# Reordered attention-loop steps and separate gate and up weight loads in a two-layer encoder kernel

**Profiler page.** One profiled execution on the slowest core, in us unless ns is written; L12 is line 12 of the kernel. 1 busy time (PEld: TensorE's weight loads), 2 busy tenths in 40 slices (PEclk: granted clock), 3 DMA queues, 4 the chain that ended last, 5 costly groups with the idle time before them and its releaser, 6 DMA issues.

```text
span 1299.7 us, 15960 instructions
## 1 busy us (share of the span) xinstructions
PE 1245.8 (96%) x5860; PEld 814.2 (63%) x5860; DVE 546.8 (42%) x837; ACT 415.2 (32%) x808; POOL 232.7 (18%) x246
## 2 busy tenths in 40 slices
PE   4999999999999999999999999899999899999996
PEld 4976567888874444444588666688888634444443
DVE  4447653342452233333463565434342513333335
ACT  4426663221222222222252467422221222222223
POOL 1343640000102111100324446100010111111000
PEclk9999999999998999999999999999999899999999
DMA  9503003334437999999913300133351599999991
GB/s 298 179 21 97 1 1 118 92 97 146 162 153 287 421 418 419 420 420 423 354 27 112 84 15 1 65 97 98 98 223 54 199 391 420 420 418 420 419 409 73
DMA packets 110521, 278.46 MB, mean 214 GB/s; under 512 B 12240, under 2 KB 74192, under 8 KB 102256
## 3 DMA queue, kind: packets, MB, share of 16 engines
q1 hardware_dynamic: 102752, 259.01, 52.2%
q0 software_dynamic: 6400, 13.74, 3.1%
q10 hardware_dynamic: 1296, 4.72, 0.9%
HBM read 279.52 MB, written 8.40 MB: 222 GB/s over the span
## 4 chain that ended last, share of the span: by engine, by line
PE 88%; DVE 4%; DMA 3%; ACT 2%; DVEq 1%; ACTq 1%; issue 1%; POOL 0%; SPq 0%
PE bank L1197 82%; PE bank L1463 2%; DMA ring<-w_gate_up 2%; PE bank L1332 2%; ACT arena L789 1%; DMA ring<-w_in 1%; DVE arena L873 1%; PE bank L1212 1%; DVE small L1023 1%; PE bank L1510 1%; ACTq L792 1%; PE bank L1395 0%; DVE small L1021 0%; PE bank L1257 0%; DVEq L1022 0%
## 5 line engine op out<-in xcount | busy, mean ns | idle before, releaser
L1197 PE MATMUL bank<-arena 128*64 128x512 f32 (+4 forms) x1410 | 319.2, 518 | 4.7 <-ACTq L755 1.9
L1197 PEld LDWEIGHTS bank<-arena 128*64 128x64 f32 (+2 forms) x1410 | 140.9, 151 | 157.2 <-issue 132.7
L1197 PE MATMUL bank<-ring,arena 128*64 128x512 f32 (+1 forms) x800 | 187.2, 599 | 0.8 <-DMA ring<-w_gate_up 0.4
L1197 PE MATMUL bank<-y_parts,chosen 128*128 128x512 f32 x512 | 134.0, 405 | 0.2
L1197 PEld LDWEIGHTS bank<-ring,arena 128*64 128x64 f32 (+1 forms) x800 | 59.9, 140 | 113.9 <-issue 112.3
L1143 DVE TENSOR_TENSOR x<-x,bank 128x512 f32<-128x512 f32 x128 | 88.0, 687 | 59.0 <-PE bank L1197 58.8
L1197 PEld LDWEIGHTS bank<-y_parts,chosen 128*128 128x128 f32 x512 | 91.2, 188 | 22.7 <-issue 3.5
L1197 PE MATMUL bank<-hT_gate_low,w_chunk_high 128*128 128x512 f32 x256 | 101.4, 396 | 2.1 <-DVE hT_gate_low L1037 2.1
L1197 PE MATMUL bank<-hT_gate_high,w_chunk_low 128*128 128x512 f32 x256 | 101.1, 395 | 0.0
L1197 PE MATMUL bank<-hT_gate_high,w_chunk_high 128*128 128x512 f32 x256 | 101.1, 395 | 0.0
L1164 DVE TENSOR_TENSOR arena<-arena,bank 128x256 f32<-128x256 f32 x32 | 13.5, 421 | 203.6 <-ACT arena L841 203.6
(11 more groups left out here) (205 smaller groups left out, 1917.2 us busy)
## 6 DMA issues: line engine op xcount, KB each, us to landing
ring<-w_gate_up SPq DMA_DIRECT2D x32, 2048.0 KB, 17.7
arena<-w_gate_up SPq DMA_DIRECT2D x32, 2048.0 KB, 18.2
ring<-w_down SPq DMA_DIRECT2D x32, 1024.0 KB, 16.8
arena<-w_down SPq DMA_DIRECT2D x32, 1024.0 KB, 17.8
ring<-w_in SPq DMA_DIRECT2D x36, 512.0 KB, 6.1
arena<-w_out SPq DMA_DIRECT2D x8, 1024.0 KB, 6.3
ring<-w_in SPq DMA_DIRECT2D x4, 1024.0 KB, 12.7
ring<-w_oa SPq DMA_DIRECT2D x16, 256.0 KB, 2.9
```

Source lines behind the costliest of these rows:

```text
L1197: return pe.matmul(out, lhsT, rhs, start=first, stop=last)
```

**Old kernel.**

- median of 3 runs: 1301.64 us (1301.5 to 1301.86)
- profiled execution, its own time: 1301.5 us
- span of its profile: 1299.7 us
- busy TensorE / VectorE / ScalarE / GpSimd: 1245.8 / 546.8 / 415.2 / 232.7 us
- mean granted TensorE clock: 0.986 of full speed
- bytes moved by DMA: 278.46 MB

**Reference program.**

```python
# D_MODEL 1024, 8 MLA heads, 8 window heads (2 KV heads), 32 experts of width 256, top 2 of the best group
h = rms_norm(x, ln_mix)
z = h @ w_in                      # c_q 384 | c_kv 256 | k_rope 32 | q_b 512 | k_b 128 | v_b 128 | g_a 1024 | g_b 1024
q  = (rms_norm(c_q, ln_cq) @ w_uq)            # MLA queries, 64 + 32 rotary per head
kv = (rms_norm(c_kv, ln_ckv) @ w_ukv)         # MLA keys and values
y_a = mla_attention(q, kv, rope(k_rope)) @ w_oa
y_b = window_attention(q_b, k_b, v_b, sink, bias) @ w_ob   # |q-k| <= 128
x = x + (sigmoid(g_a) * y_a + sigmoid(g_b) * y_b) @ w_out
h = rms_norm(x, ln_ffn)
# router: top 1 of 4 groups, then top 2 of its 8 experts, weights from the softmaxes
x = x + sum(weight_e * ((silu(h @ w_gate[e]) * (h @ w_up[e])) @ w_down[e]) for e in picked)
```

**Modification.** Five things are changed. (1) ScalarE's copies of the projections 0 to 5 go from before the exponentials of iterations 2 to 7 to behind them, and the copies of values 2 and 3 from before the exponentials of iteration 1 to behind them. (2) Projection 10 goes from behind the scores of head 13 to before them, on TensorE and in the copies, and projection 11 from behind the scores of head 14 to behind those of head 13. (3) `gate_product(0, 0)` goes behind the transposes of head 15, `gate_product(0, 1)` behind the last value product; `hT_gate_low` is computed one iteration earlier, and the gate product waits for both of its halves. (4) `token_logits` of one chunk goes behind the next addition to `x`, and one of two filler matmul blocks behind `slot_weights`. (5) The gate and up weights are two arrays and two loads of 1 MB (8 KB in a partition) in the place of one of 2 MB (16 KB in a partition).

```diff
-        PROJ_AFTER = {2: 0, 3: 1, 4: 2, 5: 3, 6: 4, 7: 5, 9: 6, 10: 7, 11: 8, 12: 9, 13: 10, 14: 11}
+        PROJ_BEFORE = {13: 10}
+        PROJ_AFTER = {2: 0, 3: 1, 4: 2, 5: 3, 6: 4, 7: 5, 9: 6, 10: 7, 11: 8, 12: 9, 13: 11}
...
                 def load_gate_up(e, s):
-                    src = w_gate_up[bass.ds(l, 1), bass.ds(e, 1)].rearrange("a b p n -> (a b p) n")
-                    sp.dma_start(slot[s][:, 0:4096], src).then_inc(gate_up_in[s], 16)
+                    for m, w in enumerate((w_gate, w_up)):
+                        src = w[bass.ds(l, 1), bass.ds(e, 1)].rearrange("a b (p k) f -> (a b p) (k f)", k=KD)
+                        sp.dma_start(slot[s][:, 2048 * m:2048 * (m + 1)], src).then_inc(gate_up_in[s], 16)
...
# ScalarE, attention loop
+                    if n in PROJ_BEFORE:
+                        proj_copy(PROJ_BEFORE[n])
                     if n == 0:
                         value_copy(0)
-                    if n == 1:
-                        value_copy(2)
-                        value_copy(3)
-                    if n in PROJ_AFTER and n < H:
-                        proj_copy(PROJ_AFTER[n])
                     if n < HEADS:
                         act.wait_ge(negmax_ready, l * HEADS + n + 1)
...
                         act.drain().then_inc(exp_done, 1)
-                    if n in PROJ_AFTER and n >= H:
+                    if n in PROJ_AFTER:
                         proj_copy(PROJ_AFTER[n])
                     if n == 0:
                         value_copy(1)
+                    if n == 1:
+                        value_copy(2)
+                        value_copy(3)
...
# VectorE, attention loop
+                    if n in PROJ_BEFORE:
+                        proj_copy(PROJ_BEFORE[n])
                     if n < HEADS:
                         dve.wait_ge(scores_ps, l * HEADS + n + 1)
...
-                    if n in (HEADS - 1, HEADS):
+                    if n in (HEADS - 2, HEADS - 1):
-                        i = n - HEADS + 1
+                        i = n - HEADS + 2
...
# VectorE, output projection
-                        token_logits(l, c - 1)
                     dve.wait_ge(out_ps, l * 8 + o + 1)
                     dve.tensor_tensor(x[:, c, n * 512:(n + 1) * 512], x[:, c, n * 512:(n + 1) * 512], bank[o][:, :], ALU.add).then_inc(x_mixed, 1)
+                    if n == 1 and c >= 1:
+                        token_logits(l, c - 1)
...
# TensorE, attention loop
-                        if j == 0 and m == 0 and k % 4 == 0:
-                            pe.wait_ge(hT_gate_low, l * 2 + 1 + k // 4)
...
                 for n in range(HEADS + 3):
-                    if n == HEADS + 1:
-
-                        pe.wait_ge(chunk0_low, l * 3 + 3)
-                        pe.wait_ge(exp_done, l * HEADS + HEADS)
-                        gate_product(0, 0)
-                    if n == HEADS + 2:
-                        gate_product(0, 1)
...
                         m.then_inc(probT_ps, 1)
+                    if n == HEADS + 1:
+
+                        pe.wait_ge(hT_gate_low, l * 2 + 2)
+                        pe.wait_ge(chunk0_low, l * 3 + 3)
+                        pe.wait_ge(exp_done, l * HEADS + HEADS)
+                        gate_product(0, 0)
+                    if n == HEADS + 2:
+                        gate_product(0, 1)
+                    if n in PROJ_BEFORE:
+                        project(PROJ_BEFORE[n])
...
# TensorE, experts
-                        pe.wait_ge(gate_up_in[2 * n + e], seen * (16 * GROUPS) + (16 * i + 16))
+                        pe.wait_ge(gate_up_in[2 * n + e], seen * (32 * GROUPS) + (32 * i + 32))
...
-                    warm(2)
+                    warm(1)
                     slot_weights(seen)
+                    warm(1)
```

More of the change, by code:

```diff
@@ L91, in encoder_kernel @@
 def encoder_kernel(nc, x_prompt, x_sample, rel_bias, w_in, ln_cq, ln_ckv, w_uq, w_ukv, w_oa,
-                   sink, w_ob, w_out, w_gr, b_gr, w_er, b_er, w_gate_up, w_down, gains, ffn_gain,
+                   sink, w_ob, w_out, w_gr, b_gr, w_er, b_er, w_gate, w_up, w_down, gains, ffn_gain,
                    c_square, c_rope, c_bucket, c_outside, y_prompt, y_sample):
@@ L1559 @@
 _INS = ["x_prompt", "x_sample", "rel_bias", "w_in", "ln_cq", "ln_ckv", "w_uq", "w_ukv", "w_oa", "sink",
-        "w_ob", "w_out", "w_gr", "b_gr", "w_er", "b_er"]
+        "w_ob", "w_out", "w_gr", "b_gr", "w_er", "b_er", "w_gate", "w_up", "w_down"]
 def kernel(**inputs):
@@ L1568 @@
     arrays = {n: np.ascontiguousarray(inputs[n]) for n in _INS}
-    both = [inputs[n].reshape(L, NE, KD, P, F).swapaxes(2, 3).reshape(L, NE, P, KD * F) for n in ("w_gate", "w_up")]
-    arrays["w_gate_up"] = np.ascontiguousarray(np.concatenate(both, 3))
-    arrays["w_down"] = np.ascontiguousarray(inputs["w_down"])
     arrays["gains"] = np.concatenate([np.stack([inputs["ln_mix"][l], inputs["ln_ffn"][l]]) for l in range(L)] + [inputs["ln_final"][None]])
     arrays["ffn_gain"] = np.ascontiguousarray(inputs["ln_ffn"].reshape(L, KD, P).swapaxes(1, 2))
+    for n in ("w_gate", "w_up"):
+        arrays[n] = np.ascontiguousarray(arrays[n].reshape(L, NE, KD, P, F).swapaxes(2, 3)).reshape(L, NE, D, F)
     arrays |= shape_constants()
```

**Forecast.** TensorE was taken to bound nearly the whole kernel. Copies 2.5 us and loop end 1.6 us made 4.1 us a layer, 8.2 us in two; loads added 0.3 us, other moves nothing: 1310 us, range 1303 to 1316.

**After the run.** The kernel now needs 1.2% more time.

| | before | changed |
|---|---|---|
| median | 1301.75 us | 1317.34 us (1315.61 to 1317.89) |
| ratio | | 1.0116 (95% interval 1.0101 to 1.0132) |
| span of the profile | 1299.7 us | 1316.5 us |
| busy TensorE | 1245.8 us | 1250.3 us |
| mean granted TensorE clock | 0.986 | 0.986 |

The account below looks back on a forecast made before the run.

Parts of the forecast that it names:

- The copies behind the exponentials: Attention loop, iterations 2 to 9: ScalarE's later copies hold projections and then scores, adding about 2.5 us to a layer.
- a later wait of 1.4 us: Attention loop: a later TensorE wait for probabilities, absorbed within the 2.5 us that the copies add to a layer.
- the end of the loop, put at 3.2 us: End of the attention loop: projections 10 and 11 and gate products moved, net loss of 1.6 us in a layer.
- two waits of 1.04 and 2.05 us and one of 0.9: End of the attention loop: TensorE waits claimed to go, the 0.9 us one being for projection 11.
- a term of 0.3 us: Experts' stage: halved row length of two thirds of the bytes may cost some DMA rate, 0.3 us added.
- The case for the other side: Attention loop: slack absorbs the copies, three end waits go, about 4 us gained per layer, 1294 us; faster given 0.09.

**Why the prediction had the right direction and half the size.**

**The main cause.** The change takes 15.1 us more (13.1 to 17.2), and about half of that, 7.9 us (5.7 to 10.2), comes from the end of the attention loop, measured with the moved projections and gate products alone. There TensorE meets new waits and, behind them, runs for some microseconds at half its clock. By itself the moved projection 10 cost 5.3 us and the moved gate products 2.9 us. ScalarE's copies behind the exponentials cost 3.5 us by themselves and the weight loads with rows of 8 KB 2.3 us. The product of these four ratios (1.0018, 1.0027, 1.0041, 1.0022) is 1.0108, for 1.0116 measured of the whole. The moves of `token_logits` and of the filler matmuls were not run alone; what is left for them, about 1 us, is within the intervals. The profiles leave them no more: from the last token transposes (but those of the last chunk) to the last block of expert matmuls the kernel before takes 250.5 us in layer 0 and 250.9 in layer 1, the one with the two loads alone 252.8 and 253.9, the changed one 252.8 and 254.4.

**The copies behind the exponentials: the right size, not every term.** The prediction followed how each projection would wait for a copy that now stands behind an exponential, and gave 2.5 us in a layer, with a later wait of 1.4 us used up. In the changed kernel the transposes of head 8 start at 151.55 us for 148.81, with 0.3 us of it from before the loop: 2.5 us. With the copies moved alone both layers showed the same 2.5 us. But the longest of the four new waits for ScalarE, 1.8 us, is projection 0 waiting for the last copy of the values, a move that the prediction did not price by itself, and the waits for GpSimd that were used up were two, of 2.4 us together. That the net agrees to a tenth is in part luck. The timed loss of 3.5 us (2.1 to 5.0) has the 5 us of the two layers at its upper end.

**The step that failed: the end of the loop, put at 3.2 us, cost 7.9.** The prediction said that two waits of 1.04 and 2.05 us and one of 0.9 would go, that projection 10 would wait 1.8 us and that the transposes of head 15 would lose the work that covered them: 1.6 us net in a layer. The direction holds: the three waits are gone, TensorE waits 1.69 us for the copy of projection 9, and the transposes of head 15 wait for their probabilities. Two things were missing.

One is a wait. The value product of heads 12 and 13 waits 2.20 us for the copies of the probabilities of head 13, which now follow the delayed exponentials 14; the prediction did not name it. In layer 0 the new waits are 1.69, 2.20 and 2.78 us, in layer 1 they are 1.69, 2.20 and 1.29 us. Less the 3.98 us that go, this is 2.7 us in layer 0 and 1.2 us in layer 1, in sum 3.9 us and not 3.2.

The other, and by an estimate the larger, is the clock: work behind a wait was costed at full clock. After the waits at the end of the loop the granted clock falls to its lower level. With the gate products moved alone, TensorE idled 3.37 us and then ran at 0.50 of full speed from 189 to 195 us, where matmuls of 512 columns started 0.43 us apart and later 0.23; the waits there account for 0.3 us of the 3.0 us lost in that layer. With the projections moved alone the clock was 0.82 for 8 us behind a wait of 2.20 us and 0.72 for 6 us behind one of 2.05 us. In the changed kernel's layer 0 the clock cost 1.4 us (14.5 us for 13.1 us of work, at 0.90), and in layer 1 about 1.5 us, where the value product behind the wait of 2.20 us took 3.63 us instead of 1.95. The kernel before has such a dip behind the wait of 2.05 us before its merge in layer 1, and none behind the same wait in layer 0, so that a wait of this length brings a fall in some places and not in others:

```profile
202.00:209.00 7.00, 6.17 (x27) 5.01 (x28) 4.04 (x2) 4.35 (x3) 0.00 (x0) 1.00 0.81 298
838.00:845.00 7.00, 6.68 (x22) 5.35 (x23) 3.53 (x2) 3.58 (x2) 0.00 (x0) 0.76 0.78 291
```

The changed kernel has no wait there and gains 1.5 us back in layer 1. So this pair of profiles understates the clock's part: both have a mean granted clock of 0.986. Over all executions the mean is 0.9848 with both edits at the end of the loop (4 executions), for 0.9875 of the kernel before beside it (17), and 0.9843 for the changed kernel (9). An estimate from the first two: 0.0027 of full speed over 1303 us is 3.5 us, which with the 3.9 us of waits is near the 7.9 us measured. It counts every low stretch of those executions, not only those behind the new waits, so the clock's share of the 7.9 us is an estimate and not shown by itself. The Trainium skill, "TensorE: Matmul & The Clock Gate", section "What's actually happening", says that 1.2 GHz is the default of TensorE's clock, that activity releases it to 2.4 GHz, and that the point of the switch varies; the row at 0.50 and the spread of these dips agree. The prediction had the mean clock of 0.986 before it and no term for it.

**The weight loads: a term of 0.3 us that measured 2.3.** The prediction saw the DMA engines full at 419 GB/s while TensorE did not idle, and put the shorter rows at almost nothing, with a tail above. But both were near their limit. While loads are ahead, TensorE sets the pace, 15.4 us for a pair of experts; once they are used up, the loads set it. With rows of 16 KB that pace is 15.6 us: in layer 1 of the kernel with the gate products moved alone, pairs came 15.57 us apart (1109.38 to 1124.95) at 420 GB/s (25.21 MB in 60 us, 6.54 MB for a pair). With rows of 8 KB it is 15.7 us at 416 GB/s, and it is reached earlier: in layer 0 the kernel before kept 15.4 us to the end, the one with the two loads only until 483 us. The two arrays alone took 2.3 us more (0.9 to 3.8). One array, one load and rows of 8 KB gave the same 416 GB/s, so it is the row length and not the number of loads that costs the rate. An estimate from these: 4.6 us more DMA time for 201 MB at 416 than at 420 GB/s, for 8,192 more packets on 16 engines, is 9 ns for each packet. The Trainium skill, "DMA: Bandwidth & Descriptors", section "Why small descriptors are slow (HBM only)", names a fixed overhead for each packet as one cause of lower rate, with a packet of 256 B as its example; here the rate falls by 1% at 8 KB, and whether by that overhead no run shows. Part of the experts' loss is open: in single profiles of kernels with rows of 16 KB the time from the last token transposes to the last block of expert matmuls goes from 249.9 to 254.1 us, the longest with the gate products moved alone.

The range of 1303 to 1316 us ended 1.3 us under the measured median. The case for the other side, that slack would absorb the copies and the end of the loop would gain 4 us in a layer, is refuted in both halves: the copies alone cost 3.5 us (2.1 to 5.0) and the end of the loop alone 7.9 us (5.7 to 10.2).

**What to carry to other kernels.**

Where TensorE waits at a point, count also what the clock costs behind the wait: read the granted clock of the microseconds that follow existing waits of that length, and add it as a range, for it comes in some executions and not in others. Before moving a copy out of a shared PSUM bank behind another operation, look at who writes that bank next: each such copy holds the next projection, and a delay of the scores comes back through the exponentials two iterations later. When a stage shows both TensorE and the DMA engines full, a per cent of load rate can cost up to a per cent of the stage as soon as the loads that are ahead are used up; here 1% of the rate over two stages of some 210 us cost 2.3 us. Keep rows long.

**What the runs showed of the hardware.**

- Loads cut by partitions, 64 at a time, kept the DMA engines at a share of 1.02 but moved 218 GB/s (450 to 550 us) instead of 420, and the kernel took 1704.83 us. The Trainium skill, "SBUF — State Buffer", section "Door 1: The DMA port swizzle (why `[64,N]` ≈ `[32,N]`)", says that partitions 0 to 63 reach 8 of the 16 ports; half the rate agrees with it, though no run here varied the partitions further.
- With two thirds of the experts' bytes in rows of 8 KB the loads moved 416 GB/s, with the same bytes in rows of 16 KB 419 to 420, in both layers and with one load or two of the shorter rows.
- A wait of 2.05 us of TensorE at the same place of the program was followed by 7 us at a granted clock of 0.76 in one layer and of 1.00 in the other, in one execution of the kernel before.
- With the gate products moved alone the times follow the clock in the main: 1299.31 us at a mean granted clock of 0.991, 1302.7 and 1304.2 us at 0.988, the other seven 1305.7 to 1310.1 us at 0.982 to 0.985. The clock doesn't explain every spread: the kernel before took 1303.43 us at 0.990 and 1307.35 us at 0.987.
